# A transformer block's opening on one core: the first modulation in quarters, two projections accumulated side by side

## The chip, the cores and the metric

The kernel runs on one core of a Trainium2 chip. The metric is the device time of one execution in microseconds (us). TensorE multiplies matrices into PSUM (8 banks of 128 x 512 floats), VectorE (DVE), ScalarE (ACT) and GpSimd (POOL) work on tiles in SBUF or PSUM, and SyncE (SP) issues nearly all transfers (DMA).

## The reference

One layer, 512 tokens, width 2048. What matters here is its first half:

```python
mod = c_act @ w_ada[l] + b_ada[l]                      # 2048 x 12288
sh1, sc1, g1, sh2, sc2, g2 = jnp.split(mod[:, None, :], 6, axis=-1)
h = rms_norm(x, norm1_w[l]) * (1.0 + sc1) + sh1
z = h @ w_in[l]                                        # 2048 x 7176
qa, ka, va, fa, qb, kb, vb, gb = jnp.split(z, splits, axis=-1)
qa = rms_norm(qa.reshape(B, S, H, d), q_norm_w[l]) ...   # ka likewise
log_f = jax.nn.log_sigmoid(fa.astype(jnp.float32) + forget_bias[l])
o_a = forgetting_attention(qa, ka, va, log_f.transpose(0, 2, 1))
...                                    # rotation and retention of qb, kb, vb, gb
mix = jnp.concatenate([o_a, o_b], axis=-1) @ w_out[l]
x = x + g1 * mix
h2 = rms_norm(x, norm2_w[l]) * (1.0 + sc2) + sh2
y = hierarchical_moe(h2, ...)          # 32 experts, top-1 group, top-2 expert
```

All of it is float32.

## The kernel before

**Projections.** Each projection makes 512 columns of z (four heads) for 512 tokens: four PSUM banks, one for each tile of 128 tokens, 16 k steps. To keep float32 precision, both factors are split into a rounded part and a rest (`w_hi`, `w_lo`, `act_hi`, `act_lo`), so a k step is 12 matmuls of 512 columns (lines 1506 to 1508). Two k steps share one chunk of w (512 KB) in a ring of four: SyncE loads `w_raw`, ScalarE rounds it into `w_hi` (L779), VectorE subtracts (`split_w`, L1062), TensorE uses it, and each waits for the next by a semaphore. The result goes out of PSUM by ScalarE (`take_z`, L785).

**Stages.** The attention heads come in two groups (g = 0, 1), each with the projections K, Q, V in that order (chunks 0 to 7, 8 to 15, 16 to 23; steps 0 to 47). Two retention groups follow with four projections each (32 chunks), then the output projection, then the routing and a loop over experts. In every stage the engines' work on the heads is put beside the projections by hand at fixed chunks c or steps: squares and norm of K in chunks 9 and 10 of a group (`square_heads`, GpSimd's root, `norm_heads`), those of Q in 17 and 18, head transposes at steps 24 to 30 and 36 to 39, scores and softmax at steps 40 to 47. Retention rotates q and k in chunks 9, 10, 17 and 18.

**The first modulation (opening).** sh1 and sc1 are two vectors of 2048. Before any projection, VectorE forms c @ w_ada by passes: tile times a scalar of c, added to `ada0_acc` (128 x 1024, L1079). There are four groups of 1024 columns with 16 passes each: shift and scale of the first half of the columns, then shift and scale of the second half. TensorE sums over the partitions (`sum_ada0`, L1491), `mod0` makes the columns of shift and scale (L1049 to L1051), ScalarE applies them to x (L770, L773), and VectorE splits (L1057). After the second group's sums the first eight k steps of K can run, after the fourth's the other eight. The forget gate's column block (8 columns) is three matmuls more for each of these k steps (L1527). x is loaded between the first pieces of w_ada, and TensorE turns it as soon as the vectors are there (`take_vectors`, L1041 to L1043; L1483; `take_xt`, L762).

**The later modulation.** The other four vectors (8 groups of 1024 columns, 16 pieces each, 128 in all) are spread over the four stages: `pieces` says which are loaded and added in which chunk, `group_at` where a group's sum ends. SyncE's order in chunk c is w's chunk, then the pieces of c. There are two buffers, so a piece is issued when the one two before it is used:

```python
for j in pieces.get((stage, c), ()):
    hold(sp, ada_used, j + 1)
    sp.dma_start(ada_raw[:, j % 2, :], ...)
```

At the end of a group TensorE turns the accumulator (`turn_ada`, L1545), and VectorE, in the chunk after, waits for that, reduces and clears (`take_ada`, L1132 to L1135) ahead of its pieces.

Of the kernel before, what the change touches and what calls it, by code (L numbers as in the profile page):

```python
# [65 lines left out]
ADA0_GROUPS = 2 * D // ADA  # L66
ADA0_RING = 4
ADA_GROUPS = 2
# [61 lines left out]
def hybrid_block(nc, A, out):  # L130
    ctx = ExitStack()
    with ctx:
# [77 lines left out]
        ada0_raw = at("ada0_raw", [P, ADA0_RING, 2 * ADA], F32, B0)  # L210
# [84 lines left out]
        w_ada = A["w_ada"].rearrange("l (p k) n -> p (l k) n", k=KT)  # L295
        w_in = A["w_in"].rearrange("l (k p) n -> p (l k) n", p=P)
# [30 lines left out]
        mod0_ready = sem("mod0_ready")  # L327
        f_in = sem("f_in")
# [105 lines left out]
        def first_chunk(g):  # L434

            return WC if g == 0 else 0
# [3 lines left out]
        for stage, (c0, c1, count) in enumerate(((WC, 18, KT), (0, 18, 2 * KT), (0, 30, 40), (0, 28, 40))):  # L440
# [17 lines left out]
        def wait_z(eng, z, t):  # L458


            if t < TT - 1:
                eng.wait_ge(z_done, (TT - 1) * z + t + 1)
            else:
                eng.wait_ge(w_used, WRING + WC * (z + 1))
# [13 lines left out]
        def _(sp):  # L478
# [13 lines left out]

            for g in range(ADA0_GROUPS):
                m, a = g // 2, g % 2
                for n in range(KT // 2):

                    hold(sp, ada0_used, KT * g + 2 * n + 2)
                    sp.dma_start(ada0_raw[:, n % ADA0_RING, :].rearrange("p (k n) -> p k n", k=2),
                                 w_ada[:, 2 * n:2 * n + 2, D * a + ADA * m:D * a + ADA * (m + 1)]).then_inc(ada0_in[n % ADA0_RING], 16)
# [232 lines left out]
        def _(act):  # L732
# [32 lines left out]
            def modulate(m):  # L765

                act.wait_ge(mod0_ready, m + 1)
                act.wait_ge(xt_out, 4 + 4 * TT)
                for k in range(8 * m, 8 * m + 8):
                    act.activation(act32[:, k, :], act32[:, k, :], ACT.Identity, scale=mod_cols[:, 16 + k:17 + k],  # L770
                                   bias=mod_cols[:, k:k + 1]).then_inc(h_scaled, 1)
                    act.wait_ge(h_scaled, k + 1)
# [1107 lines left out]
```

## Time and profile before

| | |
|---|---|
| median of three runs | 2209.5 us (2209.48 to 2210.18) |
| profiled execution, its own time | 2205.8 us |
| its span | 2204.2 us |
| TensorE busy | 1969.5 us (89%) |
| VectorE busy | 1211.6 us (55%) |
| ScalarE busy | 474.8 us (22%) |
| transfers | 632 MB, mean 287 GB/s |
| opening, up to the last sums of the first modulation | 120 us |
| group 1 of the attention begins | 275 us |
| first retention stage begins | 454 us |

Busy time is a union of modelled intervals; the span is counted from the first instruction to the last. Every time of a row is us from the start of that span, ns where it says so.

### The profile page before, as it was taken

What the parts mean: (1) busy time and instruction counts of PE and PEld (TensorE: products, weight loads), DVE (VectorE), ACT (ScalarE), POOL (GpSimd) and SP (SyncE); (2) the same over time, 40 slices, a digit from 0 to 9 for tenths busy, and PEclk for the clock granted to TensorE, in tenths of its full rate; (3) what the DMA queues carried; (4) which work ended last, traced back from release to release, by engine and by line L of the source; (5) the groups of instructions that cost most, each with busy time, mean ns of one, the idle gap of its engine ahead of it and who ended that gap; (6) DMA issues with size and microseconds to landing.
All of it is one profiled execution on the core that took longest, in us unless ns stands there. A gap on an engine that the chain in (4) does not pass through costs nothing.

```text
span 2204.2 us, 25633 instructions
## 1 busy us (share of the span) xinstructions
PE 1969.5 (89%) x9063; PEld 1172.0 (53%) x9063; DVE 1211.6 (55%) x1313; ACT 474.8 (22%) x704; POOL 108.4 (5%) x165
## 2 busy tenths in 40 slices
PE   2679999999999989889769999999899999989997
PEld 2457787688787868667643333333333333333332
DVE  5947456556656655333463565455455544554555
ACT  5223422232224222422111111111111111111111
POOL 2001000000000000200010000000000000000000
PEclk8789999999999999989879999999999999999998
DMA  9926175345556555542529999999999999999995
GB/s 373 384 94 220 62 252 196 103 162 199 184 181 219 201 172 191 218 116 93 208 109 397 408 414 413 404 401 408 404 405 404 414 406 401 398 412 401 400 412 231
DMA packets 134028, 632.02 MB, mean 287 GB/s; under 512 B 14128, under 2 KB 14232, under 8 KB 80336
## 3 DMA queue, kind: packets, MB, share of 16 engines
q1 hardware_dynamic: 126640, 602.98, 71.0%
q0 software_dynamic: 7328, 28.23, 4.0%
q8 instruction: 40, 0.66, 0.1%
q14 instruction: 20, 0.16, 0.0%
HBM read 628.49 MB, written 12.62 MB: 291 GB/s over the span
## 4 chain that ended last, share of the span: by engine, by line
PE 50%; DMA 35%; DVE 9%; issue 3%; ACT 1%; POOL 1%; SPq 1%; DVEq 0%; POOLq 0%; ACTq 0%
DMA m_raw<-in_w 31%; PE psum L1506 10%; PE psum L1508 10%; PE psum L1507 10%; PE psum L1796 9%; PE psum L1785 3%; DVE ada_acc L1079 2%; DMA ada_raw<-in_w_ada 2%; PE psum L1824 2%; DMA g_row<-mod_dram 1%; PE psum L1557 1%; DVE ada_acc L1125 1%; PE psum L1693 1%; PE psum L1583 1%; PE psum L1681 1%
## 5 line engine op out<-in xcount | busy, mean ns | idle before, releaser
L1796 PE MATMUL psum<-m_raw,xT 128*64 128x512 f32 x1056 | 513.2, 605 | 68.9 <-DMA m_raw<-in_w 58.8
L1797 PE MATMUL psum<-m_raw,xT 128*64 128x512 f32 x1056 | 515.6, 608 | 0.0
L1506 PE MATMUL psum<-w_hi,act_hi 128*128 128x512 f32 x1152 | 466.0, 405 | 42.0 <-DVE psum L1312 18.9
L1508 PE MATMUL psum<-w_hi,act_lo 128*128 128x512 f32 x1152 | 453.4, 394 | 0.0
L1507 PE MATMUL psum<-w_lo,act_hi 128*128 128x512 f32 x1152 | 453.0, 393 | 0.0
L1438 DVE TENSOR_TENSOR x<-x,psum 128x1024 f32<-128x1024 f32 x264 | 322.0, 1221 | 203.2 <-PE psum L1785 203.2
L1796 PEld LDWEIGHTS psum<-m_raw,xT 128*64 128x64 f32 x1056 | 122.2, 136 | 322.0 <-issue 319.7
L1062 DVE TENSOR_TENSOR w_lo<-w_raw,w_hi 128x1024 fp32r<-128x1024 f32 x144 | 175.9, 1224 | 205.8 <-ACT w_hi L779 203.8
L1506 PEld LDWEIGHTS psum<-w_hi,act_hi 128*128 128x128 f32 x1152 | 218.7, 190 | 95.2 <-issue 21.1
L1508 PEld LDWEIGHTS psum<-w_hi,act_lo 128*128 128x128 f32 x1152 | 218.7, 190 | 47.8
L1507 PEld LDWEIGHTS psum<-w_lo,act_hi 128*128 128x128 f32 x1152 | 219.2, 190 | 43.4
L1824 PE MATMUL psum<-m_raw,aT 128*64 128x512 f32 x528 | 234.4, 597 | 5.4 <-DVE aT L1448 3.9
L1825 PE MATMUL psum<-m_raw,aT 128*64 128x512 f32 x528 | 235.3, 599 | 0.0
L779 ACT ACTIVATE w_hi<-w_raw 128x1024 fp32r<-128x1024 f32 x144 | 151.5, 1059 | 318.5 <-DMA w_raw<-in_w_in 234.9
L1785 PE MATMUL psum<-y_parts,token_hot 128*128 128x512 f32 x528 | 196.0, 454 | 5.5 <-DVE y_parts L1458 3.9
L1785 PEld LDWEIGHTS psum<-y_parts,token_hot 128*128 128x128 f32 x528 | 79.8, 190 | 194.1 <-issue 186.5
L1125 DVE SCALAR_TENSOR_TENSOR ada_acc<-ada_raw,c_cols,ada_acc 128x1024 f32<-128x1024 f32 x128 | 164.0, 1281 | 22.7 <-DMA ada_raw<-in_w_ada 19.4
L1453 DVE SCALAR_TENSOR_TENSOR y_gated<-psum,slot_gate,g_row 128x1024 f32<-128x1024 f32 x33 | 42.4, 1284 | 234.7 <-PE psum L1825 234.7
L1022 ACT ACTIVATE y_parts<-y_gated 64x1024 fp32r<-64x1024 f32 x66 | 69.7, 1056 | 400.8 <-DVE y_gated L1453 400.0
L1824 PEld LDWEIGHTS psum<-m_raw,aT 128*64 128x64 f32 x528 | 70.0, 137 | 153.2 <-issue 152.6
L1797 PEld LDWEIGHTS psum<-m_raw,xT 128*64 128x64 f32 x1056 | 122.2, 136 | 0.0
L1013 ACT ACTIVATE uv_sb<-psum 128x512 f32<-128x512 f32 x33 | 19.7, 598 | 459.9 <-PE psum L1797 459.9
(264 smaller groups left out, 1473.1 us busy)
## 6 DMA issues: line engine op xcount, KB each, us to landing
m_raw<-in_w SPq DMA_DIRECT2D x396, 1024.0 KB, 23.5
ada_raw<-in_w_ada SPq DMA_DIRECT2D x128, 512.0 KB, 3.9
w_raw<-in_w_in SPq DMA_DIRECT2D x112, 512.0 KB, 4.8
ada_raw<-in_w_ada SPq DMA_DIRECT2D x32, 1024.0 KB, 9.1
w_raw<-in_w_out SPq DMA_DIRECT2D x32, 512.0 KB, 3.8
x_st<-in_x SPq DMA_DIRECT2D x4, 1024.0 KB, 15.8
x<-in_x POOLq DMA_DIRECT2D x4, 1024.0 KB, 12.6
h_dram<-h POOLq DMA_DIRECT2D x4, 1024.0 KB, 8.2
```

The costliest lines, as they stand in the source:

```text
L779: act.activation(w_hi[:, c % WRING, :], w_raw[:, c % WRING, :], ACT.Copy).then_inc(w_rounded, 1)
L1062: dve.tensor_tensor(w_lo[:, c % WRING, :], w_raw[:, c % WRING, :], w_hi[:, c % WRING, :].bitcast(F32), ALU.subtract).then_inc(w_split, 1)
L1125: dve.scalar_tensor_tensor(ada_acc[:, :], ada_raw[:, j % 2, :], c_cols[:, j % KT:j % KT + 1], ada_acc[:, :], ALU.mult, ALU.add).then_inc(a ...
L1438: dve.tensor_tensor(xv, xv, psum[:, bank:bank + 2, :], ALU.add).then_inc(hot_taken, 1)
L1506: mm(psum[:, t, :], act_hi[:, k, tok], wh, start=k == 0, stop=False)
L1507: mm(psum[:, t, :], act_hi[:, k, tok], wl, start=False, stop=False)
L1508: m = mm(psum[:, t, :], act_lo[:, k, tok], wh, start=False, stop=k == KT - 1)
L1785: m = mm(psum[:, (0, 6)[u % 2] + b, :], token_hot[:, P * t:P * (t + 1)], y_parts[:, DE * (2 * n + b):DE * (2 * n + b + 1)], start=True, st ...
L1796: mu = mm(psum[0:SLOTS, 4, :], xT[:, k, :], m_raw[c][:, cols], start=k == 0, stop=k == KT - 1)
L1797: mv = mm(psum[SLOTS:P, 4, :], xT[:, k, :], m_raw[c + 1][:, cols], start=k == 0, stop=k == KT - 1)
L1824: mm(psum[0:SLOTS, b, :], aT[:, f, :], m_raw[c][:, DE * b:DE * (b + 1)], start=f == 0, stop=f == FT - 1)
L1825: m = mm(psum[SLOTS:P, b, :], aT[:, f, :], m_raw[c][:, D // 2 + DE * b:D // 2 + DE * (b + 1)], start=f == 0, stop=f == FT - 1)
```

## The change

- The first modulation is made in four quarters: 512 columns of shift and the same 512 of scale side by side in one accumulator, 16 passes each. A piece is two transfers of 512 KB instead of one of 1 MB. x is loaded ahead of all of w_ada.
- After each quarter come its sums (8 columns into bank 7), `mod0`, and the modulation of four k steps.
- K and Q of group 0 are projected together: for each pair of k steps one chunk of K (banks 0 to 3) and one of Q (banks 4 to 7), so that a quarter is four chunks. Bank 7 is needed for sums, so Q's last tile is accumulated in four parts: three are copied to SBUF (`q_parts`) and joined by VectorE (`join_parts`).
- The order on VectorE and ScalarE between passes is rewritten (`between`), and the w chunks of K and Q are loaded in the opening, interleaved.
- The forget gate's matmuls move out of K's steps to steps 33 to 36, in V's first chunks; the gate's further work goes to chunk 20, the squares, norms and transposes of K and Q to chunks 17 to 20.
- The 16 pieces of the later modulation that lay in group 0 are given to the other stages: 40, 44 and 44 instead of 32, 40 and 40.

```diff
@@ constants
-ADA0_GROUPS = 2 * D // ADA
+ADA0_COLS = 512
+ADA0_GROUPS = D // ADA0_COLS
+ADA0_K = ADA0_COLS // P
 ADA0_RING = 4
+SUM_COLS = 2 * ADA0_K
@@ chunks and pieces
-            return WC if g == 0 else 0
+            return 2 * WC if g == 0 else 0
...
-        for stage, (c0, c1, count) in enumerate(((WC, 18, KT), (0, 18, 2 * KT), (0, 30, 40), (0, 28, 40))):
+        for stage, (c0, c1, count) in enumerate(((16, 18, 0), (0, 18, 40), (0, 30, 44), (0, 28, 44))):
@@ SyncE
+            def load_first(c):
+
+                hold(sp, w_split, c + 1)
+                k = 2 * (c // 2)
+                sp.dma_start(w_raw[:, c % WRING, :].rearrange("p (k n) -> p k n", k=2),
+                             w_in[:, k:k + 2, FOX_COL[c % 2]:FOX_COL[c % 2] + COLS]).then_inc(w_in_sem[c % WRING], 16)
+
+            for t in range(TT):
+                sp.dma_start(x_st[:, t, :], x_rows[t]).then_inc(x_in[t], 16)
+            first_after = {(0, 4): (0, 1), (0, 6): (2, 3), (1, 1): (4,), (1, 2): (5,), (1, 5): (6,), (1, 6): (7,)}
+            for g in (2, 3):
+                first_after.update({(g, 0): (4 * g,), (g, 2): (4 * g + 1,), (g, 5): (4 * g + 2,), (g, 7): (4 * g + 3,)})
             for g in range(ADA0_GROUPS):
...
                     hold(sp, ada0_used, KT * g + 2 * n + 2)
...
-                    if g == 0 and n < TT:
-                        sp.dma_start(x_st[:, n, :], x_rows[n]).then_inc(x_in[n], 16)
-                    if 8 * a + n in (6, 8, 10, 12):
-                        load_w(w_in, FOX_COL[0], 4 * m + (8 * a + n - 6) // 2, 0)
+                    for a in range(2):
+                        sp.dma_start(ada0_raw[:, n % ADA0_RING, :, a, :],
+                                     w_ada0[:, 2 * n:2 * n + 2, a, ADA0_COLS * g:ADA0_COLS * (g + 1)]).then_inc(ada0_in[n % ADA0_RING], 16)
+                    for c in first_after.get((g, n), ()):
+                        load_first(c)
@@ ScalarE
-            for m in range(2):
-                for c in range(4 * m, 4 * m + 4):
-                    round_w(c, 0, 0)
-                modulate(m)
+            act.wait_ge(xt_out, 4 + 4 * TT)
+            round_w(0, 0, 0)
+            round_w(1, 0, 0)
+            for g in range(ADA0_GROUPS):
+                modulate(4 * g)
+                modulate(4 * g + 1)
+                if g == 0:
+                    round_w(2, 0, 0)
+                round_w(4 * g + 3, 0, 0)
+                modulate(4 * g + 2)
+                modulate(4 * g + 3)
+                if g < ADA0_GROUPS - 1:
+                    for c in range(4 * g + 4, 4 * g + 7):
+                        round_w(c, 0, 0)
+
+                    act.wait_ge(w_used, WRING + 4 * g + 4)
+                    act.activation(q_parts[:, g, :], psum[:, 7, :], ACT.Copy).then_inc(q_part_out, 1)
...
                 for c in range(first_chunk(g), FOX_W):
                     round_w(c, FOX_W * g, FOX_W // WRING * g)
...
+                    if g == 0:
+                        if c == 17:
+                            take_z(zst, z0)
+                            take_z(v_sb, z0 + 1, TT - 1, TT)
+                        if c == 19:
+                            for h in range(HG):
+                                take_heads(kT, h, h, head_cols[:, 1:2])
+                        if c == 20:
+                            forget_log()
+                            for h in range(HG):
+                                if h == 2:
+                                    forget_round()
+                                take_heads(qT, HG + h, h, head_cols[:, 0:1])
@@ VectorE
+            def between(g, k):
+
+                if g == 0:
+                    if k == 7:
+                        take_vectors()
+                    if k in (10, 14):
+                        split_w((k - 10) // 4, 0)
+                    if k == 12:
...
+                    return
+                h0 = ADA0_K * (g - 1)
+                if k in (1, 2):
+                    split_h(h0 + k - 1)
+                if k in (4, 5):
+                    split_h(h0 + k - 2)
+                if k in (8, 12):
+                    split_w(4 * g + (k - 8) // 4, 0)
+                if g == 1 and k in (3, 6):
+                    split_w(1 + k // 3, 0)
+                if g > 1 and k in (0, 3):
+                    split_w(4 * g - 2 + k // 3, 0)
...
+                    between(g, k)
+                mod0(g)
+            split_w(14, 0)
+            split_h(12)
+            split_h(13)
+            split_w(15, 0)
+            split_h(14)
+            split_h(15)
+
+            def join_parts(chain):
+
+                dve.wait_ge(q_part_out, ADA0_GROUPS - 1)
+                chain(dve.tensor_tensor(q_parts[:, 0, :], q_parts[:, 0, :], q_parts[:, 1, :], ALU.add))
+                chain(dve.tensor_tensor(q_parts[:, 0, :], q_parts[:, 0, :], q_parts[:, 2, :], ALU.add))
+                wait_z(dve, 1, TT - 1)
+
+                dve.wait_ge(z_out, 3 * TT - 1)
+                dve.tensor_tensor(v_sb[:, TT - 1, :], q_parts[:, 0, :], psum[:, 7, :], ALU.add).then_inc(z_out, 1)
...
-                    if g == 0 and c == 9:
+                    if g == 0 and c == 20:
                         forget_gate()
-                    if g == 0 and c == 12:
                         forget_sum()
-                    if g == 0 and c == 14:
                         forget_rest()
...
+                    if g == 0:
+                        if c == 17:
+                            square_heads(z0, zst, body)
+                        if c == 18:
+                            norm_heads(0, zst)
+                            join_parts(body)
+                            square_heads(z0 + 1, v_sb, body)
+                        if c == 19:
+                            norm_heads(1, v_sb)
@@ TensorE
             def sum_ada0(g):
 
                 pe.wait_ge(ada0_used, 2 * ADA0_RING + KT * (g + 1))
-                for j in range(8):
-                    at1 = 8 * (g % 2) + j
-                    m = mm(psum[:, 5 + g // 2, at1:at1 + 1], ada0_acc[:, g % 2, P * j:P * (j + 1)], ones[:, :], start=True, stop=True)
+                if g > 0:
+                    pe.wait_ge(q_part_out, g)
+                for j in range(SUM_COLS):
+                    m = mm(psum[:, 7, j:j + 1], ada0_acc[:, g % 2, P * j:P * (j + 1)], ones[:, :], start=True, stop=True)
                 m.then_inc(ada0_sum, 1)
...
+            for c in range(2 * WC):
+                for k in (2 * (c // 2), 2 * (c // 2) + 1):
+                    pe.wait_ge(act_split, k + 1)
+                    project(k, c % 2, 0, c, lambda t: None, bank=TT * (c % 2))
+                if c % 4 == 3 and c < 2 * WC - 1:
+                    sum_ada0(c // 4 + 1)
...
-                        turn_ada(g, step, f_abs if g == 0 else o_out, 1 if g == 0 else 1 + HG * g)
-                        if 24 <= step <= 30 and step % 2 == 0:
+                            turn_ada(g, step, o_out, 1 + HG * g)
+                        elif 33 <= step <= 36:
+                            forget(4 * (step - 33), 4 * (step - 32))
+                        if g == 0 and 36 <= step <= 39:
+                            n, src = ((0, zst), (1, v_sb))[step // 38]
+                            if step % 2 == 0:
+                                pe.wait_ge(z_normed, n + 1)
+                            if step == 36:
+                                pe.wait_ge(z_out, 3 * TT)
+                            for h in (2 * (step % 2), 2 * (step % 2) + 1):
+                                transpose_heads(HG * n + h, h, lambda t: src[:, t, HD * h:HD * (h + 1)])
```

## Rows read from the trace of the kernel before

**Rows 1.** The page: busy tenths of the DMA engines in 40 slices of the span.

```profile
DMA  9926175345556555542529999999999999999995
```

**Rows 2.** Two stretches of the opening: busy us (instructions) by engine, granted clock, DMA share, GB/s.

```profile
41.00:70.00 29.00, 3.12 (x22) 3.04 (x22) 24.51 (x22) 4.57 (x6) 0.72 (x1) 0.55 1.03 398
95.00:120.00 25.00, 13.47 (x68) 10.12 (x66) 24.26 (x21) 2.12 (x2) 0.00 (x0) 0.84 1.00 390
```

**Rows 3.** The chain of waits in order of time: start, length, what.

```profile
82.66 1.29 DVE ada_acc L1079
...
86.26 1.28 DVE ada_acc L1079
...
95.09 0.76 DVE ada_acc L1075
...
120.08 3.59 PE psum L1491 x16
...
126.42 0.80 PE psum L1506
...
131.91 1.00 PE psum L1527 x3
135.63 0.69 PE psum L1527 x3
139.05 0.69 PE psum L1527 x3
...
160.57 0.61 DVE sq L1143
...
165.55 0.70 DVE ssq L1144
```

**Rows 4.** Timeline of the opening: start, length, engine, line, operation, count, idle before.

```profile
26.70 1.91 ACT L751 ACTIVATE square_out<-x_st 128x2048 f32<-128x2048 f32 x1 [1.16 <-DMA x_st<-in_x]
...
27.86 3.65 PE L1483 MATMUL psum<-ident,x_st 128*128 128x128 f32 x16 [14.13 <-DVE head_cols L1043]
...
29.27 8.02 DVE L1079 SCALAR_TENSOR_TENSOR ada_acc<-ada_raw,c_cols,ada_acc 128x1024 f32<-128x1024 f32 x6 [1.86 <-DMA ada_raw<-in_w_ada]
...
33.11 7.26 PE L1483 MATMUL psum<-ident,x_st 128*128 128x128 f32 x48 [1.61 <-ACT act L762]
```

**Rows 5.** Timelines of ScalarE, VectorE and TensorE, group 0 from the gate to step 40.

```profile
166.68 0.62 ACT L826 ACTIVATE f_e<-f_e 8x512 f32<-8x512 f32 x1
...
168.61 0.72 ACT L827 ACTIVATE f_e<-f_e,ones 8x512 f32<-8x512 f32 x1
...
171.40 2.29 DVE L1153 TENSOR_TENSOR zst<-zst,rstd 128x2048 f32<-128x2048 f32 x1 [1.45 <-POOL rstd L641]
...
230.68 0.50 PE L1506 MATMUL psum<-w_hi,act_hi 128*128 128x512 f32 x1 [0.78 <-ACT qT L790]
```

**Rows 6.** Timelines of VectorE, SyncE, ScalarE and TensorE in group 1, chunks 10 to 12.

```profile
340.84 1.22 DVE L1132 TENSOR_REDUCE mod_sum<-psum 128x8 f32<-128x1024 f32 x1 [4.24 <-PE psum L1545]
...
343.38 2.68 DVE L1125 SCALAR_TENSOR_TENSOR ada_acc<-ada_raw,c_cols,ada_acc 128x1024 f32<-128x1024 f32 x2
...
346.58 0.38 SPq L483 DMA_DIRECT2D w_raw<-in_w_in  x1
...
352.31 1.06 ACT L779 ACTIVATE w_hi<-w_raw 128x1024 fp32r<-128x1024 f32 x1 [18.27 <-DMA w_raw<-in_w_in]
...
349.45 0.50 PE L1506 MATMUL psum<-w_hi,act_hi 128*128 128x512 f32 x1 [3.19 <-DVE w_lo L1062]
```

**Rows 7.** TensorE's waits in the whole span: for whom, us in total, times, longest.

```profile
PE psum L1506 <- DVE w_lo L1062: 6.9, 4, 3.2
...
PE psum L1534 <- DVE rot L1209: 5.0, 1, 5.0
...
PE psum L1506 <- ACT zst L785: 3.0, 1, 3.0
```

**Rows 8.** VectorE's timeline, a rotation in the second retention stage.

```profile
763.13 1.22 DVE L1203 TENSOR_TENSOR rot<-zst,rot_tab 128x1024 f32<-128x1024 f32 x1
```

**Rows 9.** The stretch behind the 3.0 us stall of rows 7, columns as in rows 2.

```profile
715.00:725.00 10.00, 10.00 (x39) 8.05 (x38) 9.27 (x9) 3.10 (x5) 0.00 (x0) 0.83 0.43 147
```

More of the change, by code:

```diff
@@ L763, in take_xt, with modulate @@
                                    psum[:, q, :].rearrange("p (k s) -> p k s", k=4), ACT.Copy).then_inc(xt_out, 1)
[L765 to L772, printed above, removed]
-                    act.activation(act_hi[:, k, :], act32[:, k, :], ACT.Copy).then_inc(act_rounded, 1)
+            def modulate(k):
+                if k % ADA0_K == 0:
+                    act.wait_ge(mod0_ready, k // ADA0_K + 1)
+                act.activation(act32[:, k, :], act32[:, k, :], ACT.Identity, scale=mod_cols[:, 16 + k:17 + k],
+                               bias=mod_cols[:, k:k + 1]).then_inc(h_scaled, 1)
+                act.wait_ge(h_scaled, k + 1)
+                act.activation(act_hi[:, k, :], act32[:, k, :], ACT.Copy).then_inc(act_rounded, 1)
             def round_w(c, w0, r0):
@@ L1080, in _ @@
                                                  ALU.mult, ALU.add).then_inc(ada0_used, 1)
-                    if g == 0 and k == 7:
-                        take_vectors()
-                    if g == 1 and k in (9, 11, 13, 15):
-                        split_w((k - 9) // 2, 0)
-                    if g == 2 and k == 1:
-                        mod0(0)
-                    if g == 2 and 4 <= k <= 11:
-                        split_h(k - 4)
-                    if g == 3 and k in (2, 5, 8, 11):
-                        split_w(4 + (k - 2) // 3, 0)
@@ L1091, in _ @@
-                    if g == 1 and k == 12:
-                        dve.wait_ge(f_rounded, 1)
-                        dve.tensor_tensor(f_lo[:, :, :], f_raw[:, :, :], f_hi[:, :, :].bitcast(F32), ALU.subtract).then_inc(f_split, 1)
-            mod0(1)
-            for k in range(KT // 2, KT):
-                split_h(k)
+                    between(g, k)
[5 more added lines that the diff above has]
+            split_h(14)
@@ L1516, in _, with forget @@
             sum_ada0(0)
-            sum_ada0(1)
-            for k in range(KT):
-                if k == KT // 2:
-                    sum_ada0(2)
-                    sum_ada0(3)
-                pe.wait_ge(act_split, k + 1)
-                project(k, 0, 0, k // 2, lambda t: None)
-                if k == 0:
-                    pe.wait_ge(f_split, 1)
-                for n, (wf, act_part) in enumerate(((f_hi, act_hi), (f_lo, act_hi), (f_hi, act_lo))):
-                    m = mm(psum[0:NH, 4, :], wf[:, k, :], act_part[:, k, :], start=k == 0 and n == 0, stop=k == KT - 1 and n == 2)
-            m.then_inc(f_done, 1)
+            def forget(first, last):
+                if first == 0:
+                    pe.wait_ge(f_split, 1)
+                    pe.wait_ge(z_out, 2 * TT + 1)
+                for k in range(first, last):
+                    for n, (wf, act_part) in enumerate(((f_hi, act_hi), (f_lo, act_hi), (f_hi, act_lo))):
+                        m = mm(psum[0:NH, 4, :], wf[:, k, :], act_part[:, k, :], start=k == 0 and n == 0, stop=k == KT - 1 and n == 2)
+                if last == KT:
+                    m.then_inc(f_done, 1)
+            for c in range(2 * WC):
[4 more added lines that the diff above has]
+                    sum_ada0(c // 4 + 1)
             def transpose_heads(n, h, src):
@@ L1622, in _ @@
                             transpose_heads(8 * g + h, h, lambda t: zst[:, t, HD * h:HD * (h + 1)])
-                        if 36 <= step <= 39:
+                        if g > 0 and 36 <= step <= 39:
                             h = step - 36
```

97 lines of the change are left out of this document (50 added, 47 removed).

## The prediction

> **What bounds the kernel now.** I read the page's DMA line first: its tenths are 9 in the two opening slices and from slice 23 to the end, and mostly 1 to 7 between [rows 1]. The experts are one stream of transfers; no transfer of theirs changes, so whatever the part ahead of them gains or loses arrives at the end. Next the stages [rows 2]: in the opening the transfers fill their engines (share 1.03 and 1.00), but VectorE is just as full (24.5 of 29 us, 24.3 of 25), and TensorE has 3 and 13 us of work. The opening is bound by both, and TensorE is what stands idle. The chain of waits [rows 3] gives TensorE's price: the forget matmuls of two neighbouring k steps start at 135.63 and 139.05, so 15 matmuls take 3.41 us, 0.2275 us each. A k step of a projection (12) is 2.73 us, a chunk (two steps) 5.46, a projection 43.7. Once the projections run, TensorE's largest waits in them are three kinds, 15 us together [rows 7].
>
> All times below are us from the span's start.
>
> **Part 1, the opening.** Bytes and passes stay (64 passes of 1024 columns, 33.6 MB), but x goes first, eight w chunks more are loaded in it, and there are four points at which VectorE must have TensorE's sums before it goes on.
> - The eighth megabyte lands at 26.7 [rows 4]; then it is n = 3 of w_ada instead of x's last tile. Two passes (six take 8.02 us: 1.34 each) and take_vectors (0.7) follow, so TensorE, which waits for the vectors, starts to turn x at 30.8 instead of 27.86. That lasts 3.65 + 7.26 + 0.6 (last copy) without the 1.6 us wait for the last norm: 42.3.
> - A new wait: `split_w(0)` stands behind pass k = 10 of quarter 0. Its rounded chunk needs ScalarE, which is in `take_xt` until 42.3, then rounds f (0.4) and the chunk (1.06, [rows 6]): 43.8. VectorE finishes k = 10 at 35.6 and stands for 8 us. Then two w splits (1.2), five passes and f_lo: quarter 0 ends at 52.7. By landing times alone (15.3 MB) it would be 45.
> - Sums: 16 took 3.59 us after an idle stretch [rows 3], 8 take 1.8; mod0 0.5: 55.1.
> - Quarters 1 to 3: before, 16 passes with four w splits took 25.0 us (95.09 to 120.08). Four act splits go in too; passes that alternate with them start every 1.80 us (82.66 to 86.26 is two) instead of 1.29, so 0.5 each: 27.0. With the wait for the sums and mod0, 1.9: 28.9 a quarter. Its 10.5 MB would take 26.6 at the 390 to 398 GB/s of [rows 2]; VectorE sets the pace, and the modulation is ready at 55.1 + 3 x 28.9 = 141.8, where before it was ready at 124.1. The engines' sum without any new stop would be 134, so 134 to 147 are the ends.
> - TensorE in a quarter: 4 us until its first operands, 96 matmuls x 0.2275 = 21.8, and 2 us for the slow start that follows idleness (12 matmuls from 126.42 to 131.91 take 5.49 instead of 2.73 [rows 3]). That is 28, just under 28.9.
>
> "DMA: Bandwidth & Descriptors" (Specifications) in the Trainium skill puts a core's share of HBM at about 358 GB/s. By it a quarter's bytes would take 29.3 us and the modulation would end 1 us later; the trace disagrees, with 398 and 390 GB/s held for 29 and 25 us.
>
> **Part 2, from the modulation to the attention.** From 141.8, 2.3 us to the first act split, 96 matmuls at 21.8 plus 1.7 for the slow start: K and Q end at 167.7. Then TensorE has V's steps 32 to 39 (21.8), the 48 forget matmuls (10.9) and eight head transposes (3.6): 36.3. A wait comes on top. ScalarE takes K's heads (until 29.8 after Q's end), rounds chunk 20 (30.9), VectorE splits it (32.1) and only then does the gate's three operations (34.0); Exp to Ln is 2.65 us (166.68 to 169.33 [rows 5]), the mask copies end at 37.2, two Q heads are taken, then the rounding of the sum and the last two heads: 40.7. TensorE's step 40 waits for them. The two square/norm blocks hide: squares 5.7 (160.57 to 166.25), GpSimd and its way 5.1, norm 2.3 [rows 3, 5], the second ends 23.9 after Q's end and is wanted at 31.9. So step 40 starts at 167.7 + 40.8 = 208.5; before it started at 230.68 [rows 5]. From there to the end of V nothing differs. Gain 22.2 us; with the ends of part 1, 17 to 30.
>
> **Part 3, what moves out of V's first stage.** The 16 passes of the later modulation that group 0 had go to the next stages: 40 in 19 chunks of group 1 (before 32), 44 and 44 in the two retention stages (40 and 40). By the formula, group 1 has two in most chunks, three in chunks 9, 16 and 18, and one in 15; sums end (turn_ada, take_ada) in chunks 7 and 15 instead of 9 and 18, in retention in 5, 16, 28 and 7, 18, 28 instead of 12, 24 and 5, 17, 28. Two rules of the code matter: SyncE issues w of chunk c + 1 behind all pieces of chunk c, and a piece only when the one two before it is used. After take_ada a third piece thus keeps w back. Prices [rows 6]: take_ada to the next pass 2.5 us (340.84 to 343.38), w from issue to rounding 5.7 (346.58 to 352.31), a piece about 4.3.
>
> Group 1, counted from the end of chunk 7 (TensorE runs .87 of turning first):
> - take_ada done at 3.45, passes of chunk 8 at 6.15, split(9) 7.3: TensorE stands 1.0.
> - Piece 9c can be issued when 9a is used (10.5) and is used at 16.1; then squares to 21.9, split(10) at 23.0. TensorE wants it at 12.8: 10.2.
> - Passes, norm, split(11) at 30.4: 1.9 (or the slow start in its place).
> - End of chunk 15 at 59.4. take_ada 62.9; 16c waits for 16a; w(17) is issued at 64.7 and rounded at 71.1, and ScalarE takes Q's result only behind that rounding. Chunk 16 needs the banks: it starts at 71.75 instead of 60.3: 11.5.
> - Norm of Q behind three pieces: 91.7, wanted at 86 to 88: 4 to 6.
> The two head transposes and step 37 are done at 95.3, and 1.7 more for a slow stretch. Before, the same way took 72.6 (with its stalls: 3.19 at split(11) [rows 6], 3.0 at the norm). Loss 24 us.
>
> Retention 0: the sum that ends in chunk 5 is followed by pieces 1, 2, 1; just this stood in retention 1 and cost 3.0 at the banks [rows 7] and 1.7 of slow clock (granted 0.83 over the next 10 us [rows 9]). Chunk 16's: take_ada, a pass and a rotation of four operations (1.22 each and the gaps, 5.0 [rows 8]) ahead of split(18): 4.6 + 1.7. Chunk 28's, two passes and a head's norm: 2.3 and 2.0. In all 15.3, before 1.2: loss 14. Retention 1: the stalls of 3.0 and 5.0 with their slow stretches (11.4) go, and one of 4.8 + 1.7 at the first rotation comes: gain 5.
>
> **Sum.** -22 + 24 + 14 - 5 = +11. The profiled execution took 2205.8 (span 2204.2), so 2217; the median of the runs shown is 3.7 above it: 2221.
>
> "TensorE: Matmul & The Clock Gate" (Loop structure matters more than you think) in the Trainium skill says that a long wait for a DMA lets TensorE fall to the half clock. By that rule each quarter starts slow as well, as priced above from the row; the trace agrees (2.7 us lost after 126.42).
>
> **Rivals.**
> - The moved passes cost little: SyncE gets w(10) and w(17) out in time, so that the stalls of 10 and 11.5 us shrink under 5 together. Then the loss is below 8 in group 1, the sum -5 or less, and the kernel faster: 2198. For it: ring and double buffer held the same formula with stalls of 3 us before. Against it: 3.19 us came there with one pass fewer at the same place.
> - The opening is better than stepped: VectorE's stop at `split_w(0)` is short. 7.7 us less: 2213, or 2209 with a milder stage: no change.
> - TensorE becomes the bound in the quarters: its 28 against 28.9 has no room; with 3 us more slow clock each quarter is 2 us longer: 2227.
> - The change as such (K and Q done under the opening) can't fail to happen; TensorE's idle time there is large.
>
> **How the numbers follow.** A difference under 0.2% (4.4 us) is about what a measurement of this kernel can't tell. Forecast (2214 to 2226) 0.53; TensorE the bound 0.12; opening better 0.18; moved passes cheap 0.17. Slower are 0.48 of the forecast, the 0.12 and 0.04 of the third; no change are the forecast's lower edge (0.05) and the rest of the third (0.14); faster is the last. Slower 0.64, same 0.19, faster 0.17. Range 2203 to 2234: the lower end cuts into the fast rival, the upper takes the late end of part 1 (147).
>
> **What would show it.** mod_cols of quarter 3 at 142 (134 to 147); a stop of VectorE ahead of the first w_lo of about 8 us; step 40's first matmul near 208; TensorE's waits of about 10 and 11 us in group 1, for w_lo and for ScalarE's copy of zst; three new stalls in retention 0. Wrong, if the split of chunk 10 or the rounding of chunk 17 isn't late, or if the quarters take over 31 us.

## The result, and the profile after

| | before | after |
|---|---|---|
| median | 2209.8 us (2209.48 to 2210.46) | 2235.2 us (2232.71 to 2236.14, four runs) |
| ratio, 95% interval | | 1.0115 [1.0102, 1.0128] |
| span of the profiled execution | 2204.2 us | 2233.5 us |
| TensorE busy | 1969.5 us | 1987.6 us |

The kernel became slower by 25.4 us, where 11 were forecast. The direction and the balance (an opening that gains, stages behind it that give back more) came as foreseen; the time lies 1.2 us above the range.

The quickest way to see where the time went is to take the first matmul of each stage from both traces. In this table a time is us from the span's start, and the last column is how much the distance to the kernel before changed since the row above.

| first matmul of | before | after | difference | of this stretch |
|---|---|---|---|---|
| V of group 0 (end of K and Q) | 204.1 | 174.3 | -29.8 | -29.8 |
| step 40 of group 0 | 230.7 | 215.2 | -15.5 | +14.3 |
| group 1 | 275.3 | 262.0 | -13.2 | +2.3 |
| group 1, chunk 10 | 340.6 | 337.1 | -3.5 | +9.8 |
| group 1, chunk 17 | 385.7 | 394.0 | +8.3 | +11.8 |
| retention 0 | 453.5 | 463.8 | +10.3 | +2.0 |
| retention 1 | 663.1 | 691.9 | +28.7 | +18.4 |
| output projection | 880.4 | 905.5 | +25.1 | -3.7 |
| experts | 1152.4 | 1178.7 | +26.4 | +1.3 |

(The 29.8 at V is no gain yet: V's steps of the forget gate and the head transposes are still to come in the new order, and take 14.3 back by step 40.) The profiled execution of before was 4 us below its median and that of after 1 above, which is why the spans differ by 29.3 and the medians by 25.4; of this difference 2.9 us lie in the experts, in which nothing was changed.

The page's line of the DMA engines, as [rows 1], has its last run of 9 from slice 23 on, where it began at slice 22 before (the prediction read 23 there): the experts start 26 us later.

```profile
DMA  9952266346545755562347999999999999999995
```

**Quarter 0.** VectorE's timeline (start, length, engine, line, operation, count, idle before and for whom):

```profile
42.80 1.23 DVE L1100 TENSOR_TENSOR w_lo<-w_raw,w_hi 128x1024 fp32r<-128x1024 f32 x1 [6.12 <-ACT w_hi L794]
...
50.45 1.28 DVE L1139 SCALAR_TENSOR_TENSOR ada_acc<-ada_raw,c_cols,ada_acc 128x1024 f32<-128x1024 f32 x1
...
55.39 0.16 DVE L1087 TENSOR_TENSOR mod_cols<-psum,vec_cols 128x4 f32<-128x4 f32 x1 [3.67 <-PE psum L1562]
...
55.66 0.16 DVE L1089 SCALAR_TENSOR_TENSOR mod_cols<-mod_cols,vec_cols 128x4 f32<-128x4 f32 x1
```

The stop at `split_w(0)` is there (6.1 us; 8 were forecast), and the last pass ends at 51.7 (forecast 52.7). Then VectorE stands 3.7 us for TensorE's sums, where 1.8 were reckoned. TensorE's timeline has the reason:

```profile
51.78 3.57 PE L1562 MATMUL psum<-ones,ada_acc 128*128 128x1 f32 x16 [11.30 <-DVE ada_acc L1139]
```

Sixteen matmuls, as in [rows 3], although only eight columns are summed: each float32 sum is two records, before as well as now. Quarter 0's sums are as long as the 3.59 us of [rows 3], not half of it.

**Quarters 1 to 3.** The moments at which the modulation's columns are ready, from VectorE's timeline; the wait ahead of each stands in the row above it, in brackets:

```profile
85.43 0.16 DVE L1087 TENSOR_TENSOR mod_cols<-psum,vec_cols 128x4 f32<-128x4 f32 x1 [2.90 <-PE psum L1562]
...
85.69 0.16 DVE L1089 SCALAR_TENSOR_TENSOR mod_cols<-mod_cols,vec_cols 128x4 f32<-128x4 f32 x1
...
116.32 0.16 DVE L1087 TENSOR_TENSOR mod_cols<-psum,vec_cols 128x4 f32<-128x4 f32 x1 [3.76 <-PE psum L1562]
...
116.59 0.16 DVE L1089 SCALAR_TENSOR_TENSOR mod_cols<-mod_cols,vec_cols 128x4 f32<-128x4 f32 x1
...
147.12 0.16 DVE L1087 TENSOR_TENSOR mod_cols<-psum,vec_cols 128x4 f32<-128x4 f32 x1 [3.67 <-PE psum L1562]
...
147.39 0.16 DVE L1089 SCALAR_TENSOR_TENSOR mod_cols<-mod_cols,vec_cols 128x4 f32<-128x4 f32 x1
```

The quarters take 30.0, 30.9 and 30.8 us instead of 28.9. Quarter 2 on TensorE and ScalarE, all engines' timeline:

```profile
89.51 0.79 PE L1580 MATMUL psum<-w_hi,act_hi 128*128 128x512 f32 x1 [4.12 <-DVE act_lo L1095]
90.10 0.63 PE L1581 MATMUL psum<-w_lo,act_hi 128*128 128x512 f32 x1
...
93.52 0.55 PE L1580 MATMUL psum<-w_hi,act_hi 128*128 128x512 f32 x1
...
113.20 0.39 PE L1582 MATMUL psum<-w_hi,act_lo 128*128 128x512 f32 x1
113.62 0.60 ACT L849 ACTIVATE q_parts<-psum 128x512 f32<-128x512 f32 x1 [4.32 <-PE psum L1582]
...
114.37 1.92 PE L1562 MATMUL psum<-ones,ada_acc 128*128 128x1 f32 x16 [0.78 <-ACT q_parts L849]
```

TensorE's first matmul starts 3.8 us after the columns (85.69), the 96 matmuls last from 89.51 to 113.6 (24.1), then it waits 0.78 for ScalarE's copy of bank 7, sums for 1.92, and the columns follow 0.3 later. These parts make 30.9, the whole quarter. VectorE finished its passes 3.8 us ahead of that (the wait in the row of 116.32). So TensorE sets the pace. Its first ten matmuls run from 89.51 to 93.52, nine distances of 0.445 instead of the 0.2275 of [rows 3]: 2.0 us lost in each quarter, as reckoned. The Trainium skill ("TensorE: Matmul & The Clock Gate", Loop structure matters more than you think) shows as its bad case a loop with a long wait for a DMA ahead of every matmul, which then runs cold. The trace agrees as far as it goes: here the wait is one of 4.1 us for VectorE ahead of 96 matmuls, and these 2.0 us follow it.

The stretches (width, busy us (instructions) of TensorE, its weight loads, VectorE, ScalarE and GpSimd, granted clock, DMA share, GB/s), three quarters and the stretch from step 40 on:

```profile
56.00:86.00 30.00, 26.14 (x112) 21.40 (x112) 26.54 (x28) 11.10 (x15) 0.00 (x0) 0.88 0.96 336
86.00:117.00 31.00, 25.99 (x112) 21.28 (x112) 26.68 (x28) 10.28 (x14) 0.00 (x0) 0.89 0.97 344
117.00:147.00 30.00, 25.81 (x112) 21.23 (x112) 25.93 (x24) 9.96 (x13) 0.00 (x0) 0.89 0.72 249
...
212.00:262.00 50.00, 48.09 (x200) 33.48 (x201) 24.72 (x53) 22.47 (x55) 0.00 (x0) 0.93 0.09 26
```

The opening now has TensorE (26 of 30 us), VectorE (26.5) and, in the first two of these quarters, the transfers (0.96 and 0.97) near their end at once. Before, TensorE had 3 of 29 and 13 of 25 us of work [rows 2]. The transfers bind nothing here: from 56 to 147 VectorE has no wait for a piece, only those for the sums.

**Step 40.** K and Q end at 174.3 (forecast 167.7), step 40 starts at 215.2, 40.9 later (forecast 40.8). TensorE and ScalarE:

```profile
208.53 0.64 ACT L854 ACTIVATE f_e<-f_e 8x512 f32<-8x512 f32 x1 [3.10 <-DVE f_e L1166]
...
210.48 0.72 ACT L855 ACTIVATE f_e<-f_e,ones 8x512 f32<-8x512 f32 x1
...
212.23 1.23 PE L1614 MATMUL psum<-ident,v_sb 128*128 128x128 f32 x8 [2.24 <-ACT qT L805]
215.15 0.80 PE L1580 MATMUL psum<-w_hi,act_hi 128*128 128x512 f32 x1 [1.69 <-ACT qT L805]
```

The two waits (2.2 and 1.7 us, against the 0.78 of [rows 5]) were forecast, but not what follows them: the first matmul of step 40 takes 0.80 us instead of 0.50, and the granted clock of 212 to 262 is 0.93, where it was 1.00 at this place before. From step 40 to group 1 the kernel needs 46.9 instead of 44.6 us.

**Group 1.** TensorE's waits from 261 to 464 (for whom, us in total, times, longest):

```profile
PE psum L1580 <- ACT zst L800: 10.9, 1, 10.9
PE psum L1580 <- DVE w_lo L1100: 9.2, 2, 8.2
PE psum L1614 <- DVE zst L1215: 3.3, 1, 3.3
```

Forecast were 11.5 for the banks, 1.0 and 10.2 (and perhaps 1.9) for w_lo, and 4 to 6 for the norm. With the 0.8 us at step 40 the waits are 24.1 us, where before they were 7.0. So 17.2 of the 23.6 us that group 1 loses are waits, and 6.4 come with the slow matmuls behind them. The three stretches behind the long waits, columns as above:

```profile
337.00:347.00 10.00, 9.91 (x31) 7.95 (x32) 8.01 (x7) 0.78 (x2) 3.93 (x2) 0.70 0.56 164
386.00:396.00 10.00, 9.56 (x33) 7.75 (x34) 8.93 (x12) 2.81 (x5) 0.00 (x0) 0.76 0.62 205
405.00:415.00 10.00, 9.39 (x35) 7.69 (x36) 2.90 (x3) 2.32 (x3) 0.00 (x0) 0.69 0.36 118
```

The longest wait step by step, ahead of chunk 16 (all engines' timeline):

```profile
375.60 1.22 DVE L1194 TENSOR_REDUCE mod_sum<-psum 128x8 f32<-128x1024 f32 x1 [5.68 <-PE psum L1625]
...
378.13 2.67 DVE L1187 SCALAR_TENSOR_TENSOR ada_acc<-ada_raw,c_cols,ada_acc 128x1024 f32<-128x1024 f32 x2
379.51 0.33 SPq L496 DMA_DIRECT2D ada_raw<-in_w_ada  x1
379.94 0.38 SPq L489 DMA_DIRECT2D w_raw<-in_w_in  x1
...
384.75 1.06 ACT L794 ACTIVATE w_hi<-w_raw 128x1024 fp32r<-128x1024 f32 x1 [12.09 <-DMA w_raw<-in_w_in]
...
385.71 2.04 ACT L800 ACTIVATE zst<-psum 128x512 f32<-128x512 f32 x4
...
386.44 0.77 PE L1580 MATMUL psum<-w_hi,act_hi 128*128 128x512 f32 x1 [10.88 <-ACT zst L800]
```

VectorE turns to the sum (L1194) and only then to the passes; the third piece of the chunk waits for a pass before SyncE issues it (379.51), and w of the next chunk stands behind it in SyncE's queue (379.94). It lands and is rounded at 384.75, and behind this rounding in ScalarE's own order stand the four copies that empty the banks (385.71).

**Retention 0.** TensorE's waits from 463 to 692: three for w_lo and one for the banks, where before the longest of all was 0.7.

```profile
PE psum L1580 <- DVE w_lo L1100: 8.5, 3, 4.5
PE psum L1580 <- ACT zst L800: 3.3, 1, 3.3
```

### The profile page after: what moved, and what is told of

It reads as the page before. It is cut to its first block, busy times and chain, and to the rows that moved or that the text cites. A ratio compares the mean times of both kernels' runs of the same rounds, so it can differ in the third digit from the quotient of the medians.

```text
span 2233.5 us, 25687 instructions
## 1 busy us (share of the span) xinstructions
PE 1987.6 (89%) x9063; PEld 1183.6 (53%) x9063; DVE 1212.7 (54%) x1322; ACT 476.4 (21%) x706; POOL 107.9 (5%) x165
## 2 busy tenths in 40 slices
DMA packets 142733, 632.03 MB, mean 283 GB/s; under 512 B 14640, under 2 KB 14744, under 8 KB 89040
## 4 chain that ended last, share of the span: by engine, by line
PE 51%; DMA 34%; DVE 8%; issue 2%; ACT 1%; SPq 1%; POOL 0%; DVEq 0%; POOLq 0%; ACTq 0%
DMA m_raw<-in_w 31%; PE psum L1580 10%; PE psum L1582 10%; PE psum L1581 10%; PE psum L1888 8%; PE psum L1877 3%; PE psum L1916 2%; DMA ada_raw<-in_w_ada 2%; DVE ada_acc L1187 1%; DMA g_row<-mod_dram 1%; PE psum L1637 1%; PE psum L1663 1%; PE psum L1773 1%; DVE w_lo L1100 1%; DVE h L1407 1%
## 5 line engine op out<-in xcount | busy, mean ns | idle before, releaser
L1580 PE MATMUL psum<-w_hi,act_hi 128*128 128x512 f32 x1152 | 474.4, 412 | 76.4 <-DVE w_lo L1100 23.4
L1582 PE MATMUL psum<-w_hi,act_lo 128*128 128x512 f32 x1152 | 459.9, 399 | 0.0
L1581 PE MATMUL psum<-w_lo,act_hi 128*128 128x512 f32 x1152 | 459.8, 399 | 0.0
L1580 PEld LDWEIGHTS psum<-w_hi,act_hi 128*128 128x128 f32 x1152 | 223.3, 194 | 130.9 <-issue 32.4
L1581 PEld LDWEIGHTS psum<-w_lo,act_hi 128*128 128x128 f32 x1152 | 224.2, 195 | 45.0
```

The lines of the kernel that those rows point to most:

```text
L1580: mm(o, act_hi[:, k, tok], wh, start=k % ks == 0, stop=False)
L1581: mm(o, act_hi[:, k, tok], wl, start=False, stop=False)
L1582: m = mm(o, act_lo[:, k, tok], wh, start=False, stop=k % ks == ks - 1)
```

## The experiments

Ten kernels, each timed beside the kernel before. Ratios are to that, with their 95% interval. Starts of stages are first matmuls against the kernel before, from the traces. The diffs are shortened where they show `...`.

**1. The moved pieces alone.** The kernel before, with the later modulation's passes spread as in the changed one and the opening as it was.

```diff
-        for stage, (c0, c1, count) in enumerate(((WC, 18, KT), (0, 18, 2 * KT), (0, 30, 40), (0, 28, 40))):
+        for stage, (c0, c1, count) in enumerate(((WC, 18, 0), (0, 18, 40), (0, 30, 44), (0, 28, 44))):
...
```

> The kernel before, with only the passes of the later modulation moved as in the change (40, 44 and 44 in the three stages, none in group 0). Theory (the placement of the moved passes costs the time): group 1, retention 0 and retention 1 lose what they lose in the changed kernel, 23.6 + 18.4 - 3.7 = 38 us, and V's stage, freed of 16 passes, gives back 1 to 2: 2246 us (2240 to 2250), with waits of about 8 and 11 us in chunks 10 and 16 of group 1. Rival (the stages lose because the new opening leaves them with late buffers): 2208 to 2214.

Measured: 2240.1 us (2236.89 to 2242.99), ratio 1.0138 [1.0119, 1.0156]. That is the low end of the expected range. The moved passes cost 30 us: group 0 without them gains 5.0, group 1 loses 22.4, retention 0 17.1, retention 1 gains 3.9. TensorE's waits in group 1:

```profile
PE psum L1506 <- ACT zst L785: 10.8, 1, 10.8
PE psum L1506 <- DVE w_lo L1062: 10.2, 3, 8.8
PE psum L1534 <- DVE zst L1153: 2.7, 1, 2.7
```

They are those of the changed kernel, without its opening.

**2. The new opening alone.** The changed kernel without group 0's 16 passes of the later modulation (1024 of its columns are not computed, so this kernel leaves work out) and with the other stages as before.

```diff
-        for stage, (c0, c1, count) in enumerate(((16, 18, 0), (0, 18, 40), (0, 30, 44), (0, 28, 44))):
+        for stage, (c0, c1, count) in enumerate(((16, 18, 0), (0, 18, 32), (0, 30, 40), (0, 28, 40))):
...
-        next_piece = 0
+        next_piece = KT
...
```

> The changed kernel, with the 16 passes that it moved out of group 0 left out altogether, so the first 1024 columns of the later modulation (half of the gate g1) are not computed; the other 112 lie where they lay before. Theory: the opening's gain at the start of group 1 (13.6 us) stays to the end: 2196 us (2192 to 2200). Rival (late buffers after the new opening): the stages still lose 15 us or more, over 2212.

Measured: 2195.8 us (2193.04 to 2198.39), ratio 0.9937 [0.992, 0.9954]. Group 1 starts 14.5 us ahead, retention 0 13.7, retention 1 13.7, the output projection 12.5. So the new opening itself does not make the later stages lose. What stands between this gain of 14 and the loss of 25 is the 16 passes; whether it is their number or their places, runs 7 and 8 ask.

**3. SyncE's order.** The changed kernel, with w of chunk c + 1 issued ahead of chunk c's pieces.

```diff
+            behind = (0, -1)
...
                     load_w(w_in, FOX_COL[c // WC] + COLS * g, c, FOX_W * g)
-                    load_ada(g, c)
+                    load_ada(*behind)
+                    behind = (g, c)
...
```

> The changed kernel, with SyncE issuing the w chunk of c + 1 ahead of the pieces of chunk c. Theory (w stands behind a piece that waits for take_ada): TensorE's bank waits of 10.9 us (group 1, chunk 16) and 3.3 us (retention 0, chunk 8) shrink to under 5 and to 0, the wait in chunk 10 (8.2 us) stays as it is VectorE's own queue of three passes and squares: 2224 us (2219 to 2229). Rival (the latency of the third piece is the cost, whatever the order): 2233 to 2236.

Measured: 2232.0 us (2228.46 to 2237.39), ratio 1.0108 [1.0085, 1.0131]; the expectation missed by 8 us, and by the ratios the kernel can't be told from the changed one (1.0115 [1.0102, 1.0128]). The bank wait of 10.9 us is gone, as the theory had it, but group 1 loses 24.0 all the same (-13.4 to +10.6), since VectorE is late itself:

```profile
PE psum L1583 <- DVE w_lo L1103: 19.4, 4, 9.3
PE psum L1617 <- DVE zst L1218: 2.8, 1, 2.8
```

VectorE's timeline ahead of one of the four, 4.7 us at chunk 18:

```profile
390.49 1.28 DVE L1190 SCALAR_TENSOR_TENSOR ada_acc<-ada_raw,c_cols,ada_acc 128x1024 f32<-128x1024 f32 x1 [2.44 <-DMA ada_raw<-in_w_ada]
391.69 0.68 DVE L1208 TENSOR_TENSOR sq<-zst 128x512 f32<-128x512 f32 x1
...
397.35 1.21 DVE L1103 TENSOR_TENSOR w_lo<-w_raw,w_hi 128x1024 fp32r<-128x1024 f32 x1
```

w's chunk is there (it was rounded at 391.74); its split stands behind a third piece, for which VectorE waited 2.4 us, and behind the squares. Queue order is one part of the cause; three pieces in a chunk that also holds `take_ada` or squares are the other.

**4. The same order in the kernel before.** The same edit, made in the kernel before.

> The kernel before with the same change of SyncE's order, as a control. Theory: the bank wait of 3.0 us in retention 1 and its slow clock go (4.7 us), the rest stays: 2205 us (2202 to 2209). Rival: w in front of the pieces makes passes later by 1.3 us each in a chunk and nothing is gained: 2209 to 2213.

Measured: 2204.3 us (2203.07 to 2207.68, ten runs), ratio 0.9975 [0.9966, 0.9985]. The bank wait of 3.0 us of [rows 7] is gone. The order has a price too: in the trace retention 1 gains 4.0 us and group 1 loses 2.1, in chunk 18.

**5. TensorE lightened in the quarters.** The changed kernel, with Q's chunks of the opening projected by two of the three products (4 of 12 matmuls of a Q step are left out, so Q of group 0 is less exact).

```diff
-                    mm(o, act_hi[:, k, tok], wl, start=False, stop=False)
+                    if not short:
+                        mm(o, act_hi[:, k, tok], wl, start=False, stop=False)
...
```

> The changed kernel, without the product of act_hi and w_lo for Q's chunks in the opening (16 of a quarter's 96 matmuls, 3.6 us; Q of group 0 loses that correction). Theory (TensorE sets the pace of the quarters): its last matmul of a quarter comes before VectorE's last pass, a quarter falls from 30.0, 30.9 and 30.8 us to about 29.2 (26.8 of VectorE, 1.9 of sums, 0.5), the modulation is ready at 143.3 instead of 147.4, V begins 7.7 us earlier, 2227 us. Rival (VectorE sets the pace): only the last quarter is shorter, 3.6 us, 2231 us.

Measured: 2224.2 us (2222.44 to 2226.1), ratio 1.0069 [1.0053, 1.0086]. V starts 6.4 us earlier than in the changed kernel. From VectorE's timeline, with its wait for the sums in brackets:

```profile
55.73 0.16 DVE L1087 TENSOR_TENSOR mod_cols<-psum,vec_cols 128x4 f32<-128x4 f32 x1 [3.67 <-PE psum L1562]
...
85.16 0.16 DVE L1087 TENSOR_TENSOR mod_cols<-psum,vec_cols 128x4 f32<-128x4 f32 x1 [2.30 <-PE psum L1562]
...
114.35 0.16 DVE L1087 TENSOR_TENSOR mod_cols<-psum,vec_cols 128x4 f32<-128x4 f32 x1 [2.04 <-PE psum L1562]
...
144.34 0.16 DVE L1087 TENSOR_TENSOR mod_cols<-psum,vec_cols 128x4 f32<-128x4 f32 x1 [2.85 <-PE psum L1562]
```

The quarters are 29.4, 29.2 and 30.0 instead of 30.0, 30.9 and 30.8: 16 matmuls fewer (3.6 us) shorten one by 1.0 on average, 3.1 in three. Now TensorE waits for VectorE ahead of each sum (3.3, 2.2 and 3.0 us). So TensorE did set the pace in the changed kernel, by 1 us a quarter, and VectorE comes right behind it at 29.5, not at 28.9: 26.8 for its passes and splits (27.0 forecast), and 2.4 to 3.2 for the sums and mod0 (1.9 forecast).

**6. The first splits later.** The changed kernel, with `split_w(0)` and `split_w(1)` moved behind pass 15 of quarter 0 and pass 0 of quarter 1.

```diff
-                    if k in (10, 14):
-                        split_w((k - 10) // 4, 0)
+                    if k == 15:
+                        split_w(0, 0)
...
+                if g == 1 and k == 0:
+                    split_w(1, 0)
```

> The changed kernel, with split_w(0) behind pass 15 of quarter 0 instead of 10, and split_w(1) behind pass 0 of quarter 1. Theory (VectorE's stop of 6 us ahead of the first split is lost for good): quarter 0 ends near 46 instead of 51.7, everything after it is 5 to 6 us earlier, 2229 us. Rival (the transfers catch up with the passes that come earlier): under 2 us, 2233 to 2235.

Measured: 2228.4 us (2226.4 to 2234.02), ratio 1.0096 [1.0075, 1.0116]. The columns of quarter 0 come at 50.04 instead of 55.66, those of quarter 3 at 143.63 instead of 147.39, and step 40 3.8 us earlier. VectorE's stop cost 5.6 us where it stood; a third of that is lost again, as the quarters take 31.2 us here, and ahead of the sums of each later quarter TensorE waits 0.78 us for the copy of bank 7 and not for VectorE.

**7. The places.** The changed kernel with a table by hand: no chunk has over two pieces, and most chunks beside K's squares and norm, the rotations and a sum's end have one (two follow the sums of group 1). The sums end in other chunks (10 and 18 of group 1; 4, 14, 24; 5, 17, 28), and chunks 19 to 23 of group 1, empty so far, hold two pieces each. The stages hold 42, 46 and 40.

```diff
-        for stage, (c0, c1, count) in enumerate(((16, 18, 0), (0, 18, 40), (0, 30, 44), (0, 28, 44))):
...
+        for stage, counts in enumerate(({}, {0: 1, 1: 2, 2: 2, 3: 1, ...
+            for c, count in counts.items():
+                end = next_piece + count
...
```

> The changed kernel with the same 128 passes, none in group 0, laid by hand: 42 in group 1, 46 and 40 after it, never three in a chunk, one in chunks 8 to 10, five chunks behind chunk 18 used too, sums ending in chunks 10 and 18, 4, 14 and 24, 5, 17 and 28. Theory (the place of the third pass and of the sums is the cost): the stages lose under 5 us together, 2198 us (2194 to 2206). Rival (16 passes more in the stages are too much for the two buffers and VectorE wherever they lie): over 2215.

Measured: 2212.2 us (2206.78 to 2216.33, ten runs), ratio 1.0019 [1.0007, 1.003]: above the theory's range and below the rival's. Group 1's loss falls from 23.6 to 6.4 us, and of that 5.5 come in chunks 20 to 23, beside the attention's softmax (TensorE waits 2.1 us there for ScalarE's probabilities). Retention 0's falls from 18.4 to 9.0, with waits for the banks of 4.6 and 0.8 left.

```profile
PE psum L1578 <- ACT zst L798: 5.4, 2, 4.6
PE psum L1578 <- DVE w_lo L1098: 2.7, 2, 1.4
```

**8. Places and order.** Both edits, 7 and 3.

> The changed kernel with both edits: the number of pieces in each chunk as in the placed kernel, and SyncE issuing w of chunk c + 1 ahead of the pieces of chunk c. Apart, the order gave 3 us and the places 23 us. Theory that the two work together (with places, no wait for w_lo is left to take over from the bank waits, so that the order now removes group 1's losses of chunks 16 to 23 and most of retention 0's 9 us): group 1 begins 15.4 us ahead of the kernel before and the end comes 10 us ahead: 2200 (2196 to 2203). Rival, the two gains simply add (3 us more than placed alone): 2209 (2206 to 2212).

Measured: 2202.4 us (2193.22 to 2205.69, ten runs), ratio 0.9972 [0.9959, 0.9985]. Group 1 starts 14.2 us ahead, retention 0 6.9, the output projection 9.3. In retention 0 the bank waits are gone:

```profile
PE psum L1581 <- DVE w_lo L1101: 2.2, 3, 1.4
```

By the medians the order, which brought 3 us alone (within the noise), brings 10 once no chunk has three pieces, so the two do not simply add. Not all of the theory held: group 1 still loses 7.3 us (run 7: 6.4), 5.6 of them in chunks 20 to 23; the gain is in the retention stages. By the ratios the 16 passes cost 39 us in the changed kernel (1.0115 against run 2's 0.9937), 18 with the places of run 7, and 8 with places and order.

**9. With the later splits as well.** Edits 3, 6 and 7.

> The same with the splits of chunks 0 and 1 of w behind pass 15 of quarter 0 and pass 0 of quarter 1, as in the run that moved them alone, but without the reordering of act splits inside the quarters. If the two edits of the opening are worth what they showed apart (split later 3.8 us at step 40, the act splits moved one pass ahead the rest), this ends 3.8 us ahead of the run with places and order alone and 2 to 3 us behind the one with all: 2196 (2193 to 2199). Rival, the moved split is swallowed by TensorE's pace in the quarters, and all of the 7 us come from the earlier act splits: 2200.

Measured: 2191.6 us (2186.67 to 2199.54, four runs), ratio 0.9919 [0.99, 0.9938], 1.4 us below the expected range. Step 40 starts 21.1 us ahead of the kernel before (run 8: 16.4), but in the trace only 1.9 of these 4.7 arrive at the output projection (11.2 ahead); the medians say 11 us. The profiled execution was the slowest of the four, so the size is open between these.

**10. And act's splits one pass earlier.** Edits 3, 6 and 7, and in the quarters `split_h` a pass earlier, with `split_w` of the third chunk ahead of it.

```diff
-                if k in (1, 2):
-                    split_h(h0 + k - 1)
...
+                if g > 1 and k == 0:
+                    split_w(4 * g - 2, 0)
+                if k in (0, 1):
+                    split_h(h0 + k)
...
```

> The placement by hand, SyncE's w chunk ahead of the pieces, the first split behind pass 15, and each quarter's first act split one pass earlier. Theory: 6 us of the first stop, 1.2 us in each of three quarters (TensorE starts earlier and sets the pace), 3 to 5 us of bank waits: 2187 us (2182 to 2194). Rival (VectorE sets the pace of the quarters, so an earlier act split gives nothing): 2190 to 2196.

Measured: 2193.7 us (2192.69 to 2196.47), ratio 0.9935 [0.9919, 0.9952], which lies in the ranges of both the theory and its rival and decides nothing between them. The quarters are 30.6, 29.3 and 29.8, step 40 starts 23.1 ahead, the output projection 16.0. By its median it can't be told from run 9. Both beat the kernel before, by 0.65% (14 us, run 10) and 0.8% (16, run 9), and by these ratios the changed one by 1.8% and 1.9%.

## Why the prediction was right or wrong

| term | forecast | changed kernel | alone |
|---|---|---|---|
| opening, K and Q, V of group 0 | -22 | -13.2 | -14.5 (run 2) |
| group 1 | +24 | +23.6 | +22.4 (run 1) |
| retention 0 | +14 | +18.4 | +17.1 (run 1) |
| retention 1 | -5 | -3.7 | -3.9 (run 1) |
| sum, at the output projection | +11 | +25.1 | |

**Where it failed: the quarter.** The step "That is 28, just under 28.9" set TensorE's 28 against VectorE's 28.9. But VectorE's figure held the wait for the sums and mod0, and TensorE's held neither these nor the wait for ScalarE's copy of bank 7. Made alike, TensorE's is 28 + 0.8 + 1.9 + 0.3 = 31.0, and 30.9 is what the trace shows. So the outcome of the rival "TensorE becomes the bound", given 0.12, is what happened, though not by its mechanism: the slow clock cost the 2.0 us that were forecast, not 3 more, and the hand-overs did it. Run 5 confirms the bound and gives its size, 1 us a quarter. The rest of the 1.7 us a quarter is the wait for the sums and mod0 on VectorE's side, 2.4 to 3.2 us in that run instead of 1.9. The 6.6 us by which K and Q end late are 0.7 in quarter 0 (sums of 3.6 instead of 1.8, against a stop that was shorter), 5.0 in the other three, and 0.9 behind them.

**Sums read by half.** The 1.8 of quarter 0 comes from one reading: x16 in [rows 3] was taken for 16 sums. It is eight, of two records each. In the later quarters the sums alone take 1.92 us behind a busy TensorE, as much as the forecast had for sums and mod0 together.

**Missed: slow matmuls behind step 40.** The waits of 2.2 and 1.7 us were in the sum, the stretch at the lower clock level that follows them was not (2.3 us), though the prediction charged one for most other stalls.

**Right: the way from K's and Q's end to step 40** (40.9 us, forecast 40.8, with the two waits where they were forecast).

**Group 1: right waits at the right places, but the total is partly luck.** It is 23.6 us against 24. By parts the wait for w_lo was 8.2 (10.2 forecast), the wait for the banks 10.9 (11.5), the norm 3.3 (4 to 6), each smaller than forecast. The slow stretches made up for it: they cost 6.4 us more than before, where the forecast had one of 1.7 and another in place of a wait of 1.9. Run 1 shows that the moved passes alone cause them, so the rival "the moved passes cost little" is refuted: they cost 30 us where nothing is done for them. But the rule named for it, w behind the pieces in SyncE's queue, was only one part of the cause. Run 3 takes it away and gains 3 us by the medians, within the noise; runs 7 and 8 show that the places must change for it to matter.

**Retention 0: right places, small sizes.** Chunks 5 to 9: 7.0 us, forecast 4.7. Chunks 16 to 19: 8.4, forecast 6.3. Chunks 28 to 31: 5.5, forecast 4.3. These are 21 against 15.3; 2.6 of before's own losses go, forecast 1.2. The waits themselves were 11.8 us, forecast 11.9. What was too small is what goes with them: the slow start, and 0.8 us at the start of each of the three for the turn of the accumulator. The stretch behind the stall of 4.5 us:

```profile
586.00:596.00 10.00, 9.68 (x35) 7.85 (x36) 7.43 (x7) 0.88 (x2) 0.00 (x0) 0.69 0.59 193
```

Its granted clock is 0.69, not the 0.83 of [rows 9] from which 1.7 us were taken: 12 matmuls stand at the lower level. From chunk 8 to 10 the kernel loses 2.7 us in this way, from 18 to 20 2.9. Retention 1 gave 3.7 instead of 5.

**The range** was said to take in the late end of the opening (147). That end is 5.2 us behind the forecast's 141.8 and makes 2226; what the other 8 us up to 2234 stood for is not said. The opening came at 147.5, K and Q another 0.9 later, step 40's slow matmuls took 2.3, retention 0 went 4.4 the same way and retention 1 1.3; less 0.4 in group 1 these are the 14 us by which the forecast was off. TensorE as the bound of the quarters was given 0.12, though the prediction's own working left it under 1 us of room.

## What to carry to other kernels

Before two engines' loads of a stage are compared, put the same hand-overs into both: a wait for the other engine, a copy or a sum that one cycle contains belongs to the other engine's cycle as well. Work that is moved out of a stage needs slots, not a count: 16 passes of 1.3 us, spread by a formula, cost 30 us more than at their old place (run 1) and 39 more than none at all (run 2). Spread by hand with at most two in a chunk, and with the critical load ahead of them in the queue, they still cost 8 more than none, and of the opening's gain of 14 us 6 were left (run 8). Two such edits may each look small alone, since the wait that one removes is taken over by the next: try them together before dropping them.

## What the runs showed of the hardware

- A float32 matmul with a one-column operand is two records: eight column sums of 128 x 128 by 1 took 1.92 us behind a busy TensorE and 3.57 us after 11.3 us of idleness.
- In a stretch after a stall of 3 to 11 us TensorE ran at half pace here: matmuls of 512 columns started 0.43 us apart instead of 0.23. After the stall of 4.5 us ahead of 586.32 this holds for 12 matmuls and costs 2.9 us. Two shorter waits did it too: after those of 2.2 and 1.7 us around 213, with 1.2 us of transposes between them, it cost 2.3, and the granted clock of 212 to 262 was 0.93.
- The same bytes fill the DMA engines more in the new opening: 344 GB/s at a share of 0.97, and in run 10 379 at 1.04 and 352 at 0.99, where before 390 stood at 1.00 [rows 2]. A piece is two transfers now, and the page counts 142,733 packets instead of 134,028; that this is the cause is not shown. The prediction's 26.6 us for a quarter's 10.5 MB would be 28 to 30 at these rates (an estimate), so the transfers too have little room left, though VectorE has no wait for them in these quarters of the changed kernel.
